# Gate products of the mixing layer in rounded parts, with GpSimd splitting tokens and weight pieces, and another rotation of the weight slots

## The chip, the cores and the metric

The kernel runs on one core of a Trainium2 chip. The metric is the device time of one execution in microseconds. The kernel before takes 1719.94 us (median of three runs, 1719.81 to 1720.07).

Five engines work side by side, each on its own list of instructions: TensorE (PE in the profile, its weight loads PEld), VectorE (DVE), ScalarE (ACT), GpSimd (POOL) and SyncE (SP), whose queue starts the weight transfers. They wait for one another through semaphores.

## The reference

A decoder trunk of two layers over 256 tokens of width 1024. What matters here:

```python
for layer in range(DEPTH):
    h = rmsnorm(x, mix_norm[layer])
    proj = h @ w_in[layer]                      # 1024 x 5560
    (..., gate_logits) = split(proj)            # the last 3 x 1024 columns are gates
    y_sb, y_nsa, y_mla = three attention mixers, each @ its w_o
    g = sigmoid(gate_logits + b_gate[layer]).reshape(B, S, 3, D)
    merged = g[:, :, 0] * y_sb + g[:, :, 1] * y_nsa + g[:, :, 2] * y_mla
    x = x + merged @ w_out[layer]
    h = rmsnorm(x, ffn_norm[layer])
    x = x + (swiglu(h) if layer % 2 == 0 else moe_swiglu(h))   # dense, then top 2 of 8 experts
```

All inputs and the output are float32.

## The kernel before

Tokens lie in two tiles of 128 (t = 0, 1), the width in eight blocks k of 128 rows. The input projection is cut into chunks of 512 columns: chunks 0 to 4 feed the mixers, chunks 5 to 10 are gates. A weight chunk of 2 MB goes into one of four slots of a ring in SBUF; SyncE's list fixes the order of the loads, and `weight_chunks` names the slot of each. A load waits until the slot's former tenant is used up (`chunk_free`).

A float32 product on TensorE is made in one of two ways. Plain: `mm` on float32 tiles (`project`). In rounded parts: each operand is split into a rounded high part of type fp32r and a remainder of the same type, and three products replace the plain one: high x high, remainder x high, high x remainder. Chunks 0 to 6 (`project_split`), the output projection and the feed-forward parts use rounded parts; ScalarE makes the high parts, VectorE the remainders. Chunk 7 and the late chunks 8 to 10 use plain products.

The late chunks are spread over the attention. Ten jobs of attention (two of the latent mixer, eight of the sparse one; the first token tile has 128 keys, the second 256) pass through 12 steps. In step s TensorE's list holds: scores of job s, then a share of the late gate products, then the values of job s-2, then the turn (transposes) of the probabilities of job s-1. VectorE in step s reads the scores and takes the row maxima of job s, then scales the probabilities of job s-1; ScalarE makes the exponentials of job s, copies the turned probabilities of job s-1 and the output of job s-2. `LATE_PRODUCTS` spreads the 48 late products (3 chunks, 2 token tiles, 8 blocks k) evenly over steps 0 to 10, one unit (chunk, tile) after another. A finished unit is read out of PSUM by `projection_out`, on ScalarE for t = 0 and on VectorE for t = 1; the units take PSUM banks 2 and 3 in turn.

Ahead of step 0 stands a chain that every engine shares: the compressed keys (`compress_hidden`, `compress_out`) whose inverse norm GpSimd computes (`ck_rstd`), a turn of them on TensorE (`kct`), the stick-breaking sums, their exponential on ScalarE, and the compressed attention on VectorE. GpSimd has nothing else to do between that norm and the norm ahead of the feed-forward part.

Behind step 11 come the gates' sigmoid on ScalarE, the output matrices of the mixers (`y`), the merge, and the output projection. Between layer 0 and layer 1 stands the load of layer 1's first chunk: ScalarE rounds its two halves first (`projection_rounded(0)` and `(1)`) and only then squares the residual for the norm (`residual_squares`), which GpSimd, VectorE and TensorE wait for.

Of the kernel before, what the change touches and what calls it, by code (L numbers as in the profile page):

```python
# [5 lines left out]
ALU = mybir.AluOpType  # L6
# [7 lines left out]
P = 128  # L14
# [35 lines left out]
LAG_TURN, LAG_PV = 1, 2  # L50
STEPS = len(JOBS) + LAG_PV

LATE_UNITS = [(c, t) for c in (8, 9, 10) for t in range(NT)]
LATE_STEPS = STEPS - 1
LATE_PRODUCTS = [[(unit, k) for n, (unit, k) in enumerate((u, k) for u in LATE_UNITS for k in range(KD))
                  if n * LATE_STEPS // (len(LATE_UNITS) * KD) == s] for s in range(STEPS)]
LATE_GATES = {s: unit for s, products in enumerate(LATE_PRODUCTS) for unit, k in products if k == KD - 1}
assert len(LATE_GATES) == len(LATE_UNITS)


def bank_uses():


    banks = {"turn": (0, 1), "proj": (2, 3), "score": (4, 5), "outp": (6, 7), "wide": (2, 3, 4, 5), "stick": (4, 5, 6, 7)}
    turns, count, plan = {kind: 0 for kind in banks}, [0] * 8, {}

    def use(kind, keys):
        for key in keys:
            b = banks[kind][turns[kind] % len(banks[kind])]
            assert key not in plan  # L70
            plan[key] = (b, count[b])
            turns[kind] += 1
            count[b] += 1

    for L in range(DEPTH):
        use("turn", [(L, "norm1", t, h) for t in range(NT) for h in range(2)])
        use("turn", [(L, "xt", t, b) for t in range(NT) for b in range(4)])
        use("turn", [(L, "mt", t, b) for t in range(NT) for b in range(2)] + [(L, "kct"), (L, "vrep")])
        for j, (kind, i, r) in enumerate(JOBS):
            if j == FIRST_SPARSE[i]:  # L80
                use("turn", [(L, "pc", i)])
            use("turn", [(L, "p", j, half) for half in range(2)])
# [5 lines left out]
        use("proj", [(L, "proj", *LATE_GATES[s]) for s in sorted(LATE_GATES)])  # L88
# [67 lines left out]
def trunk(nc, a, out):  # L156
# [5 lines left out]
    with ExitStack() as ctx:  # L162
        def sb(name, shape, dt=F32):
            return ctx.enter_context(nc.sbuf_tensor(name, shape, dt))
# [71 lines left out]
        out_hi = [w_hi[2][:, :], in_lo[1][:, :]]  # L236
        out_lo = [n_lo[:, :, :].rearrange("p k q -> p (k q)"), w_lo[2][:, :]]
        h_lo = m_lo
        ident = sb("ident", [P, P])
        tri_ge = sb("tri_ge", [P, P])  # L240
        ones = sb("ones", [P, P])
# [85 lines left out]
        v_done, a_done, g_done = sem("vector_done"), sem("scalar_done"), sem("gpsimd_done")  # L327
        setup_pe, setup_dve = sem("setup_pe"), sem("setup_dve")
        sq_ready, sums_ready, rstd_ready, xn_ready = sem("sq_ready"), sem("sums_ready"), sem("rstd_ready"), sem("xn_ready")
        head_sq, head_sums, head_rstd, heads_normed = sem("head_sq"), sem("head_sums"), sem("head_rstd"), sem("heads_normed")  # L330
        cmp_x_ready = sem("cmp_x_ready")
        mla_in, mla_rope_in, mla_sq, mla_sums, mla_rstd, mla_ready = (
# [118 lines left out]
        def _(sp):  # L451
# [3 lines left out]
            def chunk_free(key):  # L455

                L, kind = key[0], key[1]
                if kind == "in" and key[2] < SPLIT_CHUNKS:
                    sp.wait_ge(in_lo_ready, L * IN_HALVES + 2 * key[2] + 2)
                elif kind == "in":  # L460
                    bank_written(sp, (L, "proj", key[2], NT - 1))
# [117 lines left out]
        def _(pool):  # L579
# [48 lines left out]
            for L in range(DEPTH):  # L628
                residual_norm(2 * L)
                for t in range(NT):  # L630
                    pool.wait_ge(head_sums, NT * L + t + 1)
                    link(nc.gpsimd.tensor_tensor(sums[:, t, :], sums[:, t, :], inv_n[:, :], ALU.mult))
                    link(nc.gpsimd.tensor_scalar(sums[:, t, :], sums[:, t, :], 1.0, EPS, ALU.mult, ALU.add))
                    nc.gpsimd.tensor_tensor(sums[:, t, :], sums[:, t, :], mhalf[:, :], ALU.pow).then_inc(head_rstd, 1)
                for t in range(NT):
                    pool.wait_ge(mla_sums, NT * L + t + 1)
                    inverse_norm(msum[:, t, :], MQ, mla_rstd)
                pool.wait_ge(ck_sums, L + 1)
                inverse_norm(ksum[0:N_CMP, :], HD, ck_rstd)
                residual_norm(2 * L + 1)  # L640


# [29 lines left out]
        def _(act_e):  # L672
# [53 lines left out]
            def mixers(L):  # L726
# [78 lines left out]
                for t in range(NT):  # L805
                    for b in range(2):
                        key = (L, "mt", t, b)
                        read_out(key, mT[0:MQ, 4 * b:4 * b + 4, P * t:P * t + P],
                                 ps[0:MQ, bank(key), :].rearrange("p (j q) -> p j q", j=4))
                act_e.wait_ge(stick_t, L + 1)  # L810
                act(stick, stick, ACT.Exp).then_inc(stick_w, 1)
                for i in range(NT):
# [5 lines left out]
                for s in range(STEPS):  # L818
# [6 lines left out]
                    if s in LATE_GATES and LATE_GATES[s][1] == 0:  # L825
                        projection_out(L, *LATE_GATES[s])
# [203 lines left out]
        def _(dve):  # L1030
# [129 lines left out]
            def mixers(L):  # L1160
# [131 lines left out]
                for s in range(STEPS):  # L1292
# [7 lines left out]
                    if s in LATE_GATES and LATE_GATES[s][1] == 1:  # L1300
                        projection_out(L, *LATE_GATES[s])

                def output_remainder(j):
                    dve.wait_ge(out_hi_ready, 4 * L + j + 1)
# [366 lines left out]
        def _(pe):  # L1671
# [42 lines left out]
            def project(L, c, t, ks=range(KD)):  # L1714

                c0, w = CHUNKS[c]
                key = (L, "proj", c, t)
                if ks[0] == 0:
                    bank_taken_over(pe, key)
                    weights_landed(pe, (L, "in", c))  # L1720
                wv = slot_view(slot_of((L, "in", c)), KD, w)
                b = ps[:, bank(key), 0:w]
                for k in ks:
                    mm(b, hT[:, k, P * t:P * t + P], wv[:, k, :], start=(k == 0), stop=False)  # L1724
                if ks[-1] == KD - 1:
                    done(add_gate_bias(L, c, b), key)

            def add_gate_bias(L, c, b):
# [177 lines left out]
            def mixers(L):  # L1906
# [86 lines left out]
                for s in range(STEPS):  # L1993
                    late = LATE_PRODUCTS[s]
                    if s < len(JOBS):
                        job_scores(L, s)
                    for unit, k in late:
                        project(L, *unit, (k,))
# [334 lines left out]
```

## Time and profile before

| | |
|---|---|
| median of the runs | 1719.94 us |
| the profiled execution | 1720.95 us |
| its span | 1719.2 us |
| TensorE busy | 1681.7 us (98%) |
| VectorE / ScalarE busy | 1267.4 / 1003.7 us |
| GpSimd busy | 60.4 us |
| mean granted TensorE clock | 0.993 |

The span runs from the first to the last instruction; the profiled execution's own time has 1.75 us around it. Steps 0 to 11 of layer 0 lie from 145 to 219 us, those of layer 1 from 600 to 673 us. A busy TensorE is not one at its peak: matmuls are pipelined, and a row's duration overlaps with the next one's, so that the spacing of their starts gives the price of one. A plain float32 matmul leaves two records in the trace.

### The profile page before, as it was taken

Reading aid. Unit: us, or ns where it says so; the run is one execution under the profiler, and the core shown is the slowest. Engines: PE = TensorE matmul, PEld = TensorE weight load, DVE = VectorE, ACT = ScalarE, POOL = GpSimd, SP = SyncE. Lnnn points to the kernel's source line nnn. Section 1 sums busy time; section 2 is a strip of 40 time slices with the busy share of each in tenths; the row PEclk is TensorE's granted clock in tenths of the full one; section 3 lists DMA queues with packets and bytes.
Section 4 is the critical chain, followed back from the end, with each engine's and each line's share of the span. In section 5 each row is a group of like instructions: output and inputs, shape, how many; then the busy total and the mean of one; then the engine's idle time right before and its main releaser. Section 6 shows DMA issues by size and latency. Waiting matters only on the chain.

```text
span 1719.2 us, 18912 instructions
## 1 busy us (share of the span) xinstructions
PE 1681.7 (98%) x7764; PEld 1306.0 (76%) x7764; DVE 1267.4 (74%) x1138; ACT 1003.7 (58%) x925; POOL 60.4 (4%) x88
## 2 busy tenths in 40 slices
PE   9999999999899999989999999999999999999998
PEld 7766557888787655678888888888888888888886
DVE  5655546444456544678998988988988989989887
ACT  4433435343334345357777777777777777777774
POOL 1100000000001100000000000000000000000002
PEclk9999999999999999989999999999999999999999
DMA  9454236453344622679999999999999999999992
GB/s 311 164 175 150 67 122 247 170 195 123 138 154 162 225 67 99 241 278 388 356 376 383 360 378 386 360 382 376 363 389 376 363 388 368 375 382 357 383 373 99
DMA packets 205779, 475.09 MB, mean 276 GB/s; under 512 B 7131, under 2 KB 21057, under 8 KB 205688
## 3 DMA queue, kind: packets, MB, share of 16 engines
q1 hardware_dynamic: 201908, 462.76, 74.3%
q0 software_dynamic: 2624, 9.44, 1.5%
q10 hardware_dynamic: 1156, 1.61, 0.3%
q8 instruction: 64, 1.05, 0.2%
q14 instruction: 27, 0.22, 0.0%
HBM read 468.01 MB, written 5.79 MB: 276 GB/s over the span
## 4 chain that ended last, share of the span: by engine, by line
PE 88%; DVE 6%; ACT 2%; issue 1%; DMA 1%; POOL 1%; DVEq 0%; ACTq 0%
PE ps L2095 59%; PE ps L1724 7%; PE ps L1752 5%; PE ps L2026 3%; PE ps L1759 3%; DVE w_lo L1463 2%; PE ps L2124 1%; PE ps L2046 1%; ACT w_hi L940 1%; PE ps L1859 1%; PE ps L1803 1%; PE ps L1845 1%; PE ps L1892 1%; PE ps L2053 1%; DMA arena<-in_dense_w_gate_dram 0%
## 5 line engine op out<-in xcount | busy, mean ns | idle before, releaser
L1463 DVE TENSOR_TENSOR w_lo<-arena,w_hi 128x2048 fp32r<-128x2048 f32 (+1 forms) x366 | 828.7, 2274 | 177.7 <-ACT w_hi L940 176.8
L940 ACT CAST w_hi<-arena 128x2048 fp32r<-128x2048 f32 (+1 forms) x366 | 694.1, 1897 | 224.5 <-PE ps L2095 224.5
L2095 PE MATMUL ps<-w_hi,e_hi 128*128 128x512 f32 x896 | 356.7, 398 | 0.0
L2095 PE MATMUL ps<-w_hi,e_lo 128*128 128x512 f32 x896 | 351.0, 392 | 0.0
L2095 PE MATMUL ps<-w_lo,e_hi 128*128 128x512 f32 x896 | 241.4, 391 | 0.0
L2095 PEld LDWEIGHTS ps<-w_lo,e_hi 128*128 128x128 f32 x896 | 168.4, 188 | 37.0
L2095 PEld LDWEIGHTS ps<-w_hi,e_lo 128*128 128x128 f32 x896 | 168.6, 188 | 35.1
L2095 PEld LDWEIGHTS ps<-w_hi,e_hi 128*128 128x128 f32 x896 | 168.5, 188 | 34.8
L2095 PE MATMUL ps<-w_hi,a_hi 128*128 128x512 f32 x532 | 167.8, 397 | 3.0 <-DVE a_lo L1431 3.0
L2095 PE MATMUL ps<-w_hi,a_lo 128*128 128x512 f32 x532 | 165.5, 392 | 0.0
L2095 PE MATMUL ps<-w_lo,a_hi 128*128 128x512 f32 x532 | 142.2, 392 | 0.0
L2095 PEld LDWEIGHTS ps<-w_hi,a_hi 128*128 128x128 f32 x532 | 98.1, 188 | 26.4 <-DVE a_lo L1431 6.2
L1724 PE MATMUL ps<-arena,hT 128*128 128x512 f32 x256 | 117.3, 600 | 0.0
L2095 PEld LDWEIGHTS ps<-w_hi,a_lo 128*128 128x128 f32 x532 | 100.0, 188 | 22.3
L2095 PEld LDWEIGHTS ps<-w_lo,a_hi 128*128 128x128 f32 x532 | 100.0, 188 | 22.0
L917 ACT CAST a_hi<-ps 128x512 fp32r<-128x512 f32 (+1 forms) x68 | 39.1, 582 | 92.5 <-PE ps L2124 92.5
L685 ACT COPY arena<-ps 128x512 f32<-128x512 f32 (+3 forms) x70 | 34.4, 524 | 99.0 <-PE ps L1859 33.6
L1752 PE MATMUL ps<-in_hi,w_hi 128*128 128x512 f32 (+1 forms) x224 | 88.7, 396 | 0.2 <-DVE n_lo L1168 0.2
L1752 PE MATMUL ps<-in_hi,n_lo 128*128 128x512 f32 (+1 forms) x224 | 88.0, 393 | 0.0
L1724 PEld LDWEIGHTS ps<-arena,hT 128*128 128x128 f32 x256 | 46.8, 190 | 51.4 <-issue 49.5
L735 ACT CAST in_hi<-arena 128x2048 fp32r<-128x2048 f32 (+1 forms) x28 | 52.4, 1875 | 54.7 <-PE ps L1759 42.7
L2095 PE MATMUL ps<-w_hi,h_hi 128*128 128x512 f32 (+1 forms) x192 | 71.0, 376 | 0.6 <-DVE hT L1048 0.6
(342 smaller groups left out, 1760.0 us busy)
## 6 DMA issues: line engine op xcount, KB each, us to landing
arena<-in_moe_w_gate_dram SPq DMA_DIRECT2D x56, 2048.0 KB, 10.6
arena<-in_moe_w_up_dram SPq DMA_DIRECT2D x56, 2048.0 KB, 10.7
arena<-in_moe_w_down_dram SPq DMA_DIRECT2D x56, 2048.0 KB, 9.9
arena<-in_w_in_dram SPq DMA_DIRECT2D x19, 2048.0 KB, 8.0
arena<-in_dense_w_gate_dram SPq DMA_DIRECT2D x5, 2048.0 KB, 7.9
arena<-in_dense_w_up_dram SPq DMA_DIRECT2D x5, 2048.0 KB, 8.9
arena<-in_dense_w_down_dram SPq DMA_DIRECT2D x5, 2048.0 KB, 7.7
arena<-in_nsa_cmp_w_dram SPq DMA_DIRECT2D x4, 2048.0 KB, 8.8
```

Source lines behind the costliest of these rows:

```text
L685: nc.scalar.copy(dst, src).then_inc(bank_free[bank(key)], 1)
L735: nc.scalar.copy(in_hi[j % 2][:, 0:w], src).then_inc(in_hi_ready, 1)
L917: nc.scalar.copy(a_hi[:, t if T > 1 else u % 2, 0:w], ps[:, turn_bank(t), 0:w]).then_inc(a_hi_ready, 1)
L940: nc.scalar.copy(w_hi[q % SPLIT_BUFS][:, 0:w], src[:, w * half:w * half + w]).then_inc(hi_ready, 1)
L1463: V.tensor_tensor(w_lo[q % SPLIT_BUFS][:, 0:w], src[:, w * half:w * half + w], w_hi[q % SPLIT_BUFS][:, 0:w].bitcast(F32), ALU.subtract).th ...
L1724: mm(b, hT[:, k, P * t:P * t + P], wv[:, k, :], start=(k == 0), stop=False)
L1752: mm(ps[:, bank(keys[t]), 0:w], part[:, rows * half + k, P * t:P * t + P], wh[:, k, :], start=(half == 0 and k == 0 and n == 0), stop=False)
L1759: ins = mm(b, n_hi[:, rows * half + k, P * t:P * t + P], wl[:, k, :], start=False, stop=last)
L1803: ins = mm(ps[64 * kv:64 * kv + CMP_ROWS, bank(key), 0:256], cmp_tokens[:, kv, c:c + 8 * (CMP_ROWS - 1) + 1:8], w1[kv][:, c, :], start=(c ...
L1845: ins = mm(o, xT[g, 4 + r, P * i:P * i + P], xT[g, 8 + a_, 0:nk], start=True, stop=True)
L2026: ins = mm(ps[:, bank(key), :], yT[:, k, P * t:P * t + P], wo[k // 4][:, k % 4, 512 * h:512 * h + 512], start=(k == ks[0]), stop=(k == ks[ ...
L2095: ins = mm(out_, lhs, rhs, start=(opening and k == 0 and n == 0), stop=(closing and k == rows - 1 and n == len(which) - 1))
```

## The change

The late gate products are made in rounded parts.

- GpSimd splits the normalised tokens once chunk 7 has been computed: four pieces (two token tiles, two halves of k), each a rounding copy into `g_hi` and a subtraction that puts `g_lo` over the tokens. This stands in its list ahead of the compressed keys' norm.
- The 24 late weight pieces (3 chunks, 8 blocks k, 128 x 512 each) are split too. The high parts go to eight buffers `late_hi` in chunk 7's slot; the remainders `late_lo` lie over the weights themselves. ScalarE rounds the first eight pieces in two copies; GpSimd rounds the other sixteen, each once the piece eight places before it has been used, and makes all 24 remainders.
- TensorE's late work goes piece by piece: per piece, both token tiles, three products each. `LATE_SPLIT` gives steps 0 to 10 two pieces each, three in steps 8 and 9. Both units of a chunk now end in the same step (3, 7 and 10).
- The slots rotate differently. In layer 0 chunk 9 goes where chunk 10 went and the other way round; the mixers' output matrices follow into the slots of chunks 8 and 9, so that their loads wait for those chunks, and both halves of the output projection's matrix wait for chunk 10. In layer 1 the first chunk goes into the slot of the third last dense chunk and no longer into that of the last one.

```diff
+LATE_PIECES = [(c, k) for c in LATE_CHUNKS for k in range(KD)]
+PIECE_BUFS = KD
+LATE_SPLIT = [2] * 8 + [3, 3, 2, 0]
...
-        first, third = (0, 2) if L == 0 else (2, 0)
-        slots += [first, 1, third, first, 1, third, first] + [1, third, first, 3]
+        s0, s1, s2 = (0, 1, 2) if L == 0 else (0, 2, 1)
+        slots += [s0, s1, s2, s0, s1, s2, s0] + [s1, s2, s0, 3]
...
-        slots += [third, 3, 1] + [first, third, 3, 1]
+        slots += [s2, s1, 3] + [s2, s1, 3, s0]
...
-            slots += [(0, 2, 3, 1)[m % RING] for m in range(len(DENSE_CHUNKS))]
+            slots += [(2, 1, 3, 0)[m % RING] for m in range(len(DENSE_CHUNKS))]
...
+                for t in range(NT):
+                    bank_written(pool, (L, "proj", SPLIT_CHUNKS, t))
+                    for h in range(2):
+                        v = (slice(None), slice(4 * h, 4 * h + 4), slice(P * t, P * t + P))
+                        link(nc.gpsimd.tensor_copy(g_hi[t][h][:, :, :], hT[v]))
+                        nc.gpsimd.tensor_tensor(g_lo[v], hT[v], g_hi[t][h][:, :, :].bitcast(F32),
+                                                ALU.subtract).then_inc(g_lo_ready, 1)
                 pool.wait_ge(ck_sums, L + 1)
                 inverse_norm(ksum[0:N_CMP, :], HD, ck_rstd)
+                for n, (c_, k) in enumerate(LATE_PIECES):
...
+                    if n < PIECE_BUFS:
+                        pool.wait_ge(first_hi_ready, 2 * L + n // (PIECE_BUFS // 2) + 1)
+                    else:
...
+                        pool.wait_ge(late_used, PIECES * L + n + 1 - PIECE_BUFS)
+                        link(nc.gpsimd.tensor_copy(hi, piece))
+                    nc.gpsimd.tensor_tensor(late_lo[L][c_ - LATE_CHUNKS[0]][:, k, :], piece, hi.bitcast(F32),
+                                            ALU.subtract).then_inc(late_lo_ready, 1)
...
+                for half in range(2):
+                    v = slice(PIECE_BUFS // 2 * half, PIECE_BUFS // 2 * (half + 1))
+                    nc.scalar.copy(late_hi[L][:, v, :], slot_view(slot_of((L, "in", LATE_CHUNKS[0])), KD, 512)[:, v, :]
+                                   ).then_inc(first_hi_ready, 1)
...
+                mm(b, hi, w, start=(k == 0), stop=False)
+                mm(b, g_lo[:, k, P * t:P * t + P], w, start=False, stop=False)
+                ins = mm(b, hi, late_lo[L][c - LATE_CHUNKS[0]][:, k, :], start=False, stop=False)
```

GpSimd's list, at the compressed keys' norm of layer 0 (`ksum`). Before:

```order
L619 TENSOR_SCALAR msum<-msum 128x8
L621 TENSOR_TENSOR msum<-msum,mhalf 128x8
L619 TENSOR_SCALAR ksum<-ksum 15x2
L621 TENSOR_TENSOR ksum<-ksum,mhalf 15x2
L619 TENSOR_SCALAR ssum<-ssum 128x1
```

The same place after; `g_hi_68` to `g_hi_71` are the four quarters of the rounded tokens, `late_lo_75` and `late_lo_76` the remainders of chunks 8 and 9:

```order
L632 TENSOR_TENSOR msum<-msum,mhalf 128x8
L653 CAST g_hi_68<-hT 128x512
L654 TENSOR_TENSOR g_lo<-hT,g_hi_68 128x4x128
L653 CAST g_hi_69<-hT 128x512
L654 TENSOR_TENSOR g_lo<-hT,g_hi_69 128x4x128
L653 CAST g_hi_70<-hT 128x512
L654 TENSOR_TENSOR g_lo<-hT,g_hi_70 128x4x128
L653 CAST g_hi_71<-hT 128x512
L654 TENSOR_TENSOR g_lo<-hT,g_hi_71 128x4x128
L630 TENSOR_SCALAR ksum<-ksum 15x2
L632 TENSOR_TENSOR ksum<-ksum,mhalf 15x2
L667 TENSOR_TENSOR late_lo_75<-arena,late_hi_73 128x512 x8
```

Eight instructions now stand between the latent heads' norm (`msum`) and the compressed keys' norm, and 40 more follow it.

TensorE's list, step 2 of layer 0 and the scores of step 3 (L1845 scores, L1724 late product, L1885 values, L1859 turn). Before:

```order
L1845 MATMUL ps<-xT 128x128 x4
L1724 MATMUL ps<-arena,hT 128x512 x5
L1885 MATMUL ps<-arena,heads 64x128 x4
L1859 MATMUL ps<-ident,xT 128x128 x8
L1845 MATMUL ps<-xT 128x128 x4
```

After, from the second of the step's two pieces on:

```order
L1775 MATMUL ps<-late_hi_73,g_hi_69 128x512
L1776 MATMUL ps<-late_hi_73,g_lo 128x512
L1777 MATMUL ps<-late_lo_75,g_hi_69 128x512
L1775 MATMUL ps<-late_hi_73,g_hi_71 128x512
L1776 MATMUL ps<-late_hi_73,g_lo 128x512
L1777 MATMUL ps<-late_lo_75,g_hi_71 128x512
L1940 MATMUL ps<-arena,heads 64x128 x4
L1914 MATMUL ps<-ident,xT 128x128 x8
L1900 MATMUL ps<-xT 128x128 x4
```

Five plain products of the step have become twelve rounded ones, two pieces of six.

ScalarE's list, step 3 of layer 0 and the exponentials of step 4 (L880 exponentials, L685 copies out of PSUM). Before:

```order
L880 ACTIVATE heads,prob_sum<-heads,nmax 128x128 x4
L685 COPY arena<-ps 128x256 x2
L685 COPY yT<-ps 128x2x128
L880 ACTIVATE xT,prob_sum<-xT,nmax 128x128 x4
L685 COPY arena<-ps 128x256 x2
```

After:

```order
L916 ACTIVATE heads,prob_sum<-heads,nmax 128x128 x4
L714 COPY arena<-ps 128x256 x2
L714 COPY yT<-ps 128x2x128
L714 COPY arena<-ps 128x512
L916 ACTIVATE xT,prob_sum<-xT,nmax 128x128 x4
L714 COPY arena<-ps 128x256 x2
```

The read-out of a gate unit (128x512) now stands at the end of step 3, behind the copies of that step's turn, and both units of the chunk wait for a read-out in that step.

## Rows read from the trace of the kernel before

**Rows 1.** The page: the plain gate products' group; count, busy us, mean ns, idle before.

```profile
L1724 PE MATMUL ps<-arena,hT 128*128 128x512 f32 x256 | 117.3, 600 | 0.0
```

**Rows 2.** Windows: stretch, busy time of each engine, clock, DMA share; most steps.

```profile
150.00:200.00 50.00, 49.83 (x249) 26.94 (x248) 25.07 (x49) 20.96 (x82) 0.00 (x0) 1.00 0.27 85
```

**Rows 3.** The chain of waits: start, duration, what (us).

```profile
18.93 3.68 PE ps L1752 x16
...
147.05 4.29 PE ps L1724 x10
```

**Rows 4.** Timeline of TensorE, layer 0: start, duration, engine, line; idle in brackets.

```profile
151.18 1.89 PE L1842 MATMUL ps<-arena 96*128 96x256 f32 x8
...
171.11 3.70 PE L1724 MATMUL ps<-arena,hT 128*128 128x512 f32 x8
...
188.97 1.14 PE L1845 MATMUL ps<-xT 64*128 64x256 f32 x8
...
194.87 1.20 PE L1859 MATMUL ps<-ident,heads 128*128 128x128 f32 x8
...
197.07 4.56 PE L1724 MATMUL ps<-arena,hT 128*128 128x512 f32 x10
```

**Rows 5.** Timeline of VectorE, layer 0: scaled probabilities of jobs 0 and 6.

```profile
155.41 0.69 DVE L1405 TENSOR_TENSOR heads<-heads,prob_scale 128x512 f32<-128x512 f32 x1
...
193.13 1.22 DVE L1405 TENSOR_TENSOR heads<-heads,prob_scale 128x1024 f32<-128x1024 f32 x1
```

**Rows 6.** Timeline of ScalarE, layer 0.

```profile
141.27 1.48 ACT L811 ACTIVATE xn<-xn 128x1536 f32<-128x1536 f32 x1 [5.26 <-DVEq L1269]
...
170.84 0.38 ACT L685 COPY yT<-ps 128x256 f32<-128x256 f32 x1
...
183.52 0.62 ACT L685 COPY arena<-ps 128x512 f32<-128x512 f32 x1
...
196.59 0.27 ACT L685 COPY yT<-ps 128x128 f32<-128x128 f32 x1
```

**Rows 7.** Groups of GpSimd by form: count, busy us, mean ns.

```profile
L632 POOL TENSOR_TENSOR sums<-sums,inv_n 128x20 f32<-128x20 f32 x4 | 0.9, 229 | 137.4 <-DVE sums L1099 137.4
L599 POOL MEMSET stick_mask<- 128x384 f32 x1 | 0.4, 418 | 0.1
```

**Rows 8.** Timelines of VectorE and GpSimd around the compressed keys' norm, both layers.

```profile
129.42 0.69 DVE L1077 COPY arena<-ps 128x512 f32<-128x512 f32 x1 [5.15 <-PE ps L1731]
...
134.12 0.18 POOL L619 TENSOR_SCALAR ksum<-ksum 15x2 f32<-15x2 f32 x1 [24.88 <-DVE ksum L1249]
...
588.09 0.69 DVE L1077 COPY arena<-ps 128x512 f32<-128x512 f32 x1 [3.68 <-PE ps L1731]
...
590.21 0.18 POOL L619 TENSOR_SCALAR ksum<-ksum 15x2 f32<-15x2 f32 x1 [19.72 <-DVE ksum L1249]
```

**Rows 9.** Timelines of GpSimd and VectorE where both read SBUF.

```profile
75.33 3.54 POOL L634 TENSOR_TENSOR sums<-sums,mhalf 128x20 f32<-128x20 f32 x1
...
76.08 2.29 DVE L1181 TENSOR_TENSOR w_lo<-arena,in_hi 128x2048 fp32r<-128x2048 f32 x1 [1.44 <-ACT in_hi L735]
```

**Rows 10.** Timelines of VectorE and ScalarE between the layers.

```profile
439.58 3.43 DVE L1463 TENSOR_TENSOR w_lo<-arena,w_hi 128x2048 fp32r<-128x2048 f32 x2 [0.75 <-ACT w_hi L940]
...
464.71 1.28 DVE L1482 TENSOR_TENSOR x<-x,ps 128x512 f32<-128x512 f32 x2 [1.56 <-PE ps L2095]
...
457.50 0.76 ACT L917 CAST a_hi<-ps 128x256 fp32r<-128x256 f32 x2 [2.80 <-PE ps L2124]
463.75 3.71 ACT L735 CAST in_hi<-arena 128x2048 fp32r<-128x2048 f32 x2 [5.49 <-DMA arena<-in_w_in_dram]
468.41 1.04 ACT L709 ACTIVATE xn<-x 128x1024 f32<-128x1024 f32 x1
```

**Rows 11.** Windows: the clock ahead of step 0, layer 0, and between the layers.

```profile
142.00:146.00 4.00, 3.36 (x21) 2.49 (x21) 2.88 (x12) 1.78 (x5) 0.00 (x0) 0.66 1.07 240
...
474.00:476.00 2.00, 2.00 (x7) 1.61 (x6) 1.86 (x4) 1.24 (x2) 0.00 (x0) 0.50 0.00 0
```

More of the change, by code:

```diff
@@ L51 @@
 STEPS = len(JOBS) + LAG_PV
[L53 to L58, printed above, removed]
+LATE_CHUNKS = (8, 9, 10)
+LATE_PIECES = [(c, k) for c in LATE_CHUNKS for k in range(KD)]
+PIECES = len(LATE_PIECES)
+PIECE_BUFS = KD
+LATE_SPLIT = [2] * 8 + [3, 3, 2, 0]
+LATE_PRODUCTS = [[(sum(LATE_SPLIT[:s]) + n, t) for n in range(LATE_SPLIT[s]) for t in range(NT)] for s in range(STEPS)]
+LATE_GATES = [[(LATE_PIECES[n][0], t) for n, t in products if LATE_PIECES[n][1] == KD - 1] for products in LATE_PRODUCTS]
+assert sum(LATE_SPLIT) == PIECES and len(LATE_SPLIT) == STEPS
 def bank_uses():
@@ L87, in bank_uses @@
         use("proj", [(L, "proj", 7, 0), (L, "c1"), (L, "c1t"), (L, "proj", 7, 1), (L, "c2")])
-        use("proj", [(L, "proj", *LATE_GATES[s]) for s in sorted(LATE_GATES)])
+        use("proj", [(L, "proj", *unit) for units in LATE_GATES for unit in units])
         use("proj", [(L, "y", t, h, m) for t in range(NT) for h in range(2) for m in range(3)])
@@ L238, in trunk @@
         h_lo = m_lo
+        g_hi = [[rounded(f"g_hi{t}{h}", [P, KD // 2, P], PROJ0 + t * IN_COLS + c0) for h, c0 in ((0, SBQ), (1, NQ))]
+                for t in range(NT)]
+        g_lo = nc.alloc_sbuf_tensor_at("g_lo", [P, KD, SEQ], F32R, offset=hT_at)
+        late_hi = [rounded(f"late_hi{L}", [P, PIECE_BUFS, 512], slot_no[L, "in", 7] * SLOT) for L in range(DEPTH)]
+        late_lo = [[rounded(f"late_lo{L}{c}", [P, KD, 512], slot_no[L, "in", c] * SLOT) for c in LATE_CHUNKS]
+                   for L in range(DEPTH)]
         ident = sb("ident", [P, P])
@@ L329, in trunk @@
         sq_ready, sums_ready, rstd_ready, xn_ready = sem("sq_ready"), sem("sums_ready"), sem("rstd_ready"), sem("xn_ready")
+        g_lo_ready, late_lo_ready, late_used = sem("g_lo_ready"), sem("late_lo_ready"), sem("late_used")
+        first_hi_ready = sem("first_hi_ready")
         head_sq, head_sums, head_rstd, heads_normed = sem("head_sq"), sem("head_sums"), sem("head_rstd"), sem("heads_normed")
@@ L460, in chunk_free @@
                 elif kind == "in":
-                    bank_written(sp, (L, "proj", key[2], NT - 1))
+                    bank_written(sp, (L, "proj", LATE_CHUNKS[-1] if key[2] == SPLIT_CHUNKS else key[2], NT - 1))
                 elif kind in ("small", "w1"):
@@ L824, in mixers @@
                         job_out(L, s - LAG_PV)
-                    if s in LATE_GATES and LATE_GATES[s][1] == 0:
-                        projection_out(L, *LATE_GATES[s])
+                    for c_, t in LATE_GATES[s]:
+                        if t == 0:
+                            projection_out(L, c_, t)
                 for t in range(NT):
@@ L1299, in mixers @@
                             compressed_turned(L, i)
-                    if s in LATE_GATES and LATE_GATES[s][1] == 1:
-                        projection_out(L, *LATE_GATES[s])
+                    for c_, t in LATE_GATES[s]:
+                        if t == 1:
+                            projection_out(L, c_, t)
                 def output_remainder(j):
@@ L1712, in turned_output, with project, late_product @@
                     turn_residual((L, "norm2", t, h), t, h, x)
-            def project(L, c, t, ks=range(KD)):
+            def project(L, c, t):
                 c0, w = CHUNKS[c]
                 key = (L, "proj", c, t)
-                if ks[0] == 0:
-                    bank_taken_over(pe, key)
-                    weights_landed(pe, (L, "in", c))
+                bank_taken_over(pe, key)
+                weights_landed(pe, (L, "in", c))
                 wv = slot_view(slot_of((L, "in", c)), KD, w)
                 b = ps[:, bank(key), 0:w]
-                for k in ks:
+                for k in range(KD):
                     mm(b, hT[:, k, P * t:P * t + P], wv[:, k, :], start=(k == 0), stop=False)
-                if ks[-1] == KD - 1:
+                done(add_gate_bias(L, c, b), key)
+            def late_product(L, n, t):
+                c, k = LATE_PIECES[n]
+                key = (L, "proj", c, t)
+                if k == 0:
+                    bank_taken_over(pe, key)
+                if n == 0:
+                    pe.wait_ge(g_lo_ready, 2 * NT * L + 2 * t + 2)
+                if t == 0:
+                    pe.wait_ge(late_lo_ready, PIECES * L + n + 1)
+                b = ps[:, bank(key), :]
+                hi, w = g_hi[t][k // 4][:, k % 4, :], late_hi[L][:, n % PIECE_BUFS, :]
+                mm(b, hi, w, start=(k == 0), stop=False)
+                mm(b, g_lo[:, k, P * t:P * t + P], w, start=False, stop=False)
+                ins = mm(b, hi, late_lo[L][c - LATE_CHUNKS[0]][:, k, :], start=False, stop=False)
+                if t == NT - 1:
+                    ins.then_inc(late_used, 1)
+                if k == KD - 1:
                     done(add_gate_bias(L, c, b), key)
@@ L1996, in mixers @@
                         job_scores(L, s)
-                    for unit, k in late:
-                        project(L, *unit, (k,))
+                    for n, t in late:
+                        late_product(L, n, t)
                     if 0 <= s - LAG_PV < len(JOBS):
```

5 lines of the change are left out of this document (added).

## The prediction

> **What bounds the kernel now.** I read the page first: TensorE is busy for nearly the whole span, and the plain gate products have a group of their own with 256 records, two per product, so 128 products and 117.3 us [rows 1]. 96 of them are the late ones. Then a table of windows over the steps: in 150 to 200 us of layer 0 TensorE is busy for 49.83 of 50 us at full clock, GpSimd not at all, VectorE and ScalarE for half [rows 2]. So in the steps TensorE's own work sets the time, and a product made cheaper there shortens them until another engine is late. Then the timelines of TensorE, VectorE and ScalarE through two or three steps, to see how late the others could come [rows 4 to 6]; then the two places outside the steps which the change touches: the compressed keys' norm [rows 8] and the start of layer 1 [rows 10].
>
> **The late products.** Ten records, five plain products, take 4.29 us of the chain, 0.858 us each; sixteen rounded products of the same shape take 3.68 us, 0.230 us each [rows 3]. Per (piece, tile) one plain product gives way to three rounded ones: 0.858 becomes 0.690. 96 times 0.168 is 16.1 us off TensorE's list, 8.1 a layer. The twelve bias products stay.
>
> **What is given back in the steps.** (a) Step 1: before, its scores start at 151.18 and job 0's scaled probabilities end at 155.41 + 0.69 = 156.1, 4.9 us later [rows 4, 5]. TensorE will now reach that turn 1.7 (scores; the row's 1.89 overlaps the next) + 12 x 0.230 = 4.5 us after the start and wait about 0.5 us. (b) Step 7 is close to this too: the scaled probabilities end at 193.13 + 1.22 = 194.35, TensorE came at 194.87 [rows 4, 5], and will come 4 x 0.858 - 12 x 0.230 less a bias product, 0.23, so 0.4 us earlier: no wait, but no slack. Step 6 is alike; 0.1 us for both. (c) The read-out of a unit with t = 0 now stands behind the turn's copies in ScalarE's list, and the next chunk wants the same bank in the next step. In step 3 the copies end at 170.84 + 0.38 = 171.2; a read-out takes 0.62 (the row of 183.52), so 171.8, where TensorE starts the late work at 171.1 [rows 4, 6]: 0.75 us of wait. Likewise in step 8: 196.59 + 0.27 + 0.6 = 197.5 against 197.07, 0.4 us. Both engines' times move together when a step shortens, so I keep these differences. Sum of (a) to (c): 1.75 us a layer, 3.5 us.
>
> **GpSimd's prices.** The trace has no wide copy or subtraction of GpSimd. A memset of 384 columns takes 0.418 us, a 20-column product 0.229 us [rows 7]: about 0.2 us and, by the memset, some 0.83 ns a column for one stream. I take 0.2 + 512 x 0.83 ns = 0.63 us for a copy and, reading two inputs in turn, 0.2 + 2 x 0.43 = 1.07 us for a subtraction, with 0.08 us between linked ones. As bounds I take 0.56 us for either (the memset stretched to 512 columns) and 2.29 us (what VectorE takes for four times the columns, rows 9). The Trainium skill's "GPSIMD Engine Reference", section "Elementwise — side-by-side cycle accounting", gives 4497 ns for a subtraction-like instruction of 2048 columns; a quarter of the length is an estimate of 1.2 us, by which the sum below would be 0.4 us longer.
>
> A layer's pieces then cost 8 x 1.15 + 16 x 1.86 = 39 us. GpSimd starts them when ScalarE has rounded the first half, and ScalarE does that while it idles for 5.26 us ahead of its exponential at 141.27 [rows 6]; two casts of 1.9 us (as the two of 3.71 in rows 10) fit. From about 138 us on, 39 us of work stand against 65 us until step 10 needs its last piece, and the buffers let GpSimd run four steps ahead: hidden, at these prices.
>
> **The compressed keys' norm.** GpSimd now splits token tile 1 ahead of it. It can begin when chunk 7's second unit is done, at 129.42 in layer 0 and 588.09 in layer 1 (VectorE's read-out starts there), and takes 2 x (0.71 + 1.15) = 3.7 us: to 133.1 and 591.8. The norm started at 134.12 and 590.21 [rows 8]. Nothing is lost in layer 0, 1.6 us in layer 1, where TensorE, VectorE and ScalarE wait in turn on what follows: I book 1.5 us. In layer 0 TensorE idled about as long at this place and its mean granted clock was 0.66 at 142 to 146, so partly at 1.2 instead of 2.4 GHz [rows 11]; if layer 1 now does the same, the small products ahead of step 0 cost 1.4 us more. I book half, 0.7 us. Token tile 0's split at 112 to 116 us lies under chunk 7's products.
>
> **The port that GpSimd and VectorE share.** GpSimd will read SBUF through most of the steps. In the trace the one overlap is a GpSimd instruction of 3.54 us from 75.33, inside which VectorE's two-input subtraction ran its normal 2.29 us [rows 9]: no cost. But that GpSimd instruction moves 20 columns. The Trainium skill's "SBUF — State Buffer", section "Who interferes with whom", speaks against the change: a VectorE instruction with two SBUF inputs and a GpSimd instruction that reads SBUF block each other fully, for the whole instruction. The row disagrees as far as it reaches; by the rule the sum would be 3 us longer than mine, by the row 3 us shorter. For the bound from above I let each of VectorE's two-input instructions wait half a subtraction, 0.53 us: six small ones ahead of step 0 (3.2 us late, about 2 us of it on TensorE once steps 0 and 1 are shorter) and the scalings in the two or three steps without slack (1 us): 3 us a layer, 6 us. Zero and 6; as the row moves too little to decide, I take 3 us.
>
> **The start of layer 1.** Before, ScalarE has rounded its last part of the dense layer at 457.50 + 0.76 = 458.3, then idles 5.49 us for layer 1's first chunk, rounds both halves to 467.5, and squares tile 1 from 468.41 [rows 10]. That chunk's load had waited for the last dense chunk. Its new slot is that of the third last, whose second remainder is the first of the pair from 439.58, so free by 442 [rows 10]: the load lands long before 458. ScalarE then rounds from 458.3 to 462.0 and squares tile 1 when VectorE's last residual sum, 464.71 + 1.28 = 466.0, is there: 2.4 us earlier than before, and so does all that follows. I count -2.4 us and no clock: TensorE idles less here, but may still fall to half clock as before (0.50 at 474, rows 11).
>
> **Other loads.** Chunk 9's load now waits for the compressed keys' second product as chunk 10's did; the mixers' output matrices and both halves of the output projection's load later, the last ones from step 10 on, some 10 us before ScalarE rounds them. I cost these at nothing; if that cover were gone, a 2 MB load late by some us would stand in the open.
>
> **The sum.** -16.1 + 3.5 + 1.5 + 0.7 + 3.0 - 2.4 = -9.8 us on the profiled execution's 1720.95 us: 1711.15. The median of the runs lies 1.0 us lower, so 1710.1 us, 0.57% faster. A measurement of this kernel can tell about 0.2% (3.4 us) from no change.
>
> **Rivals.**
> 1. The shared port blocks fully (the bound of 6 us above): 1713.1 us. For it: half of VectorE's work ahead of step 0 has two inputs. Against: rows 9.
> 2. The steps are set by the loop scores, VectorE, ScalarE, turn and not by TensorE: then they keep their length, and -2.4 + 1.5 + 0.7 leave 1719.7 us, no change. For it: step 7's slack of 0.5 us. Against: the 49.83 of 50 us, and steps 2 to 5, whose jobs have 128 keys and where VectorE idles for some us.
> 3. The slower side: GpSimd is the bound. It decides from 65/39 = 1.67 times my prices. At twice, still below the upper bound of a subtraction: the pieces end at 140 + 78 = 218 against 214.5, where the late work ended before: +3.5 in layer 0; in layer 1 the token split takes 7.4 us and holds the norm up by 5.3 us besides: +9. With -2.4 and +0.7 that is 1730.7 us. For it: nothing in the trace shows such an instruction. Against: the slope of rows 7.
> 4. Better: no port cost (-3.0), the read-outs' and step 1's waits halved (-1.7), and TensorE at full clock where layer 1 starts: eight products of 0.43 instead of 0.23 us and the turns ahead, -2.0. That gives 1703.4 us.
>
> **How the numbers follow.** Forecast 0.48 (its own range 1706 to 1713), rival 1 0.15, rival 2 0.10, rival 3 0.12, rival 4 0.15. Faster by over 0.2% (under 1716.5): the forecast, 1 and 4, 0.78. Within: rival 2, 0.10. Slower: rival 3, 0.12. The range runs from 1702.5, below rival 4, to 1719.5: it leaves out rival 3 and about half of rival 2.
>
> **What would show it.** In the profile after: three groups of late products at starts 0.23 us apart; steps 0 to 11 some 6 us shorter in each layer; waits of TensorE in steps 4 and 8 on ScalarE's read-out, in step 1 on VectorE; GpSimd's copies near 0.6 and subtractions near 1.1 us; the norm of layer 1 held up by 1.6 us; layer 1's first load starting near 442 us less what layer 0 has gained. Two-input instructions of VectorE longer than before beside GpSimd's would show the port. TensorE waiting on GpSimd's remainders would prove the forecast wrong, and so would steps of unchanged length.

## The result, and the profile after

The changed kernel takes 1715.88 us (median of ten runs, 1714.25 to 1719.55) against 1719.83 for the kernel before in the same comparison: a ratio of 0.9983 over all runs (0.9977 by the two medians), 95% interval 0.9975 to 0.9991. It is faster, but by 4 us where 9.8 were forecast, and the time lies inside the forecast's whole range and outside its own (1706 to 1713). The profiled execution took 1716.71 us with a span of 1715.0; the span before was 1719.2.

The products did what was forecast. The timeline of TensorE in step 0 of layer 0 (start, duration, engine, line; idle time and what ended it in brackets) has the three kinds 0.23 us apart, where a plain product took 0.858 [rows 3]:

```profile
147.73 0.39 PE L1775 MATMUL ps<-late_hi,g_hi 128*128 128x512 f32 x1
147.96 0.39 PE L1776 MATMUL ps<-late_hi,g_lo 128*128 128x512 f32 x1
148.19 0.40 PE L1777 MATMUL ps<-late_lo,g_hi 128*128 128x512 f32 x1
```

GpSimd is not the bound. Its two late groups over both layers (count, busy us, mean ns, idle before) are what [rows 7] were to price; undisturbed, a copy takes 0.61 us (forecast 0.63) and a subtraction 1.27 (1.07):

```profile
L667 POOL TENSOR_TENSOR late_lo<-arena,late_hi 128x512 fp32r<-128x512 f32 x48 | 67.0, 1409 | 6.3 <-ACT late_hi L843 3.7
L666 POOL CAST late_hi<-arena 128x512 fp32r<-128x512 f32 x32 | 20.8, 649 | 22.2 <-PE ps L1777 22.2
```

What is new are TensorE's waits. The same timeline, layer 0, those rows with idle time that the kernel before did not have at that place [rows 2, 4]; in order: scores of step 0, turn in step 1, first product in step 4, turns in steps 6 and 7, first product in step 8:

```profile
146.07 1.13 PE L1897 MATMUL ps<-arena 96*128 96x128 f32 x8 [1.53 <-DVE arena L1314]
...
156.07 0.66 PE L1914 MATMUL ps<-ident,heads 128*128 128x128 f32 x4 [1.25 <-DVE heads L1442]
...
169.37 0.50 PE L1775 MATMUL ps<-late_hi,g_hi 128*128 128x512 f32 x1 [0.58 <-ACT arena L714]
...
184.69 0.66 PE L1914 MATMUL ps<-ident,arena 128*128 128x128 f32 x4 [1.00 <-DVE arena L1442]
...
191.74 1.09 PE L1914 MATMUL ps<-ident,heads 128*128 128x128 f32 x8 [0.84 <-DVE heads L1442]
...
194.28 0.50 PE L1775 MATMUL ps<-late_hi,g_hi 128*128 128x512 f32 x1 [0.38 <-ACT arena L714]
```

Four of the six end on VectorE; the first waits for a row of VectorE (L1314) that stands right behind the 1.30 us below. VectorE's timeline at these places, behind it GpSimd's at three of them, and last VectorE's in the kernel before:

```profile
142.39 0.77 DVE L1319 TENSOR_TENSOR arena<-arena,cmax 128x120 f32<-128x120 f32 x1
...
144.35 1.30 DVE L1326 TENSOR_TENSOR arena<-arena,csum 128x120 f32<-128x120 f32 x1
...
154.37 1.64 DVE L1442 TENSOR_TENSOR heads<-heads,prob_scale 128x512 f32<-128x512 f32 x1
...
182.74 0.82 DVE L1440 TENSOR_TENSOR prob_scale<-prob_scale,ngate 128x4 f32<-128x4 f32 x1
```

```profile
138.05 10.02 POOL L667 TENSOR_TENSOR late_lo<-arena,late_hi 128x512 fp32r<-128x512 f32 x8 [2.81 <-ACT late_hi L843]
...
154.19 1.28 POOL L667 TENSOR_TENSOR late_lo<-arena,late_hi 128x512 fp32r<-128x512 f32 x1
155.40 1.08 POOL L666 CAST late_hi<-arena 128x512 fp32r<-128x512 f32 x1
...
182.26 1.28 POOL L667 TENSOR_TENSOR late_lo<-arena,late_hi 128x512 fp32r<-128x512 f32 x1
```

```profile
142.22 0.28 DVE L1283 TENSOR_TENSOR arena<-arena,cmax 128x120 f32<-128x120 f32 x1
...
143.79 0.28 DVE L1290 TENSOR_TENSOR arena<-arena,csum 128x120 f32<-128x120 f32 x1
...
186.85 0.16 DVE L1403 TENSOR_TENSOR prob_scale<-prob_scale,ngate 128x4 f32<-128x4 f32 x1
```

Ahead of step 0 the first eight subtractions of GpSimd follow one another for 10 us, and the two 128x120 instructions, 0.28 us long before, take 0.77 and 1.30 beside them. The scaling of job 0 took 0.69 us before [rows 5] and takes 1.64: it starts 0.18 us behind a subtraction of GpSimd and ends 0.54 us after that one's end at 155.47. The product of 128x4, 0.16 us long before, takes 0.82 and ends where the subtraction from 182.26 does. It goes the other way round too: the copy from 155.40 has to sit out VectorE's scaling, 1.08 instead of 0.61 us.

In layer 1 the compressed keys' norm waits for the split of token tile 1, as the order of GpSimd's list has it. GpSimd's timeline (its norm started 2.23 us behind the second product of the compressed keys before, now 4.13), then TensorE's, then a window with the clock in the third column from the end:

```profile
584.66 1.26 POOL L654 TENSOR_TENSOR g_lo<-hT,g_hi 128x512 fp32r<-128x512 f32 x1
586.00 0.18 POOL L630 TENSOR_SCALAR ksum<-ksum 15x2 f32<-15x2 f32 x1
```

```profile
587.41 0.20 PE L2010 MATMUL ps<-ident,arena 15*128 15x15 f32 x1 [2.10 <-DVE arena L1288]
```

```profile
588.00:592.00 4.00, 4.00 (x16) 3.59 (x17) 1.24 (x3) 1.58 (x1) 4.00 (x4) 0.57 1.05 391
```

TensorE idles 2.10 us and then gets a mean granted clock of 0.57, mostly 1.2 of 2.4 GHz.

Stages, in us, between the starts of rows in TensorE's timeline: A is from the second product of the compressed keys to the scores of step 0, B from there to the first product of y, C from that to layer 1's first product. The median of the runs is in the last column, the kernel before in that comparison behind the stroke.

| run | A, layer 0 | B, layer 0 | C | A, layer 1 | B, layer 1 | median / before |
|---|---|---|---|---|---|---|
| before | 13.33 | 74.39 | 254.40 | 12.38 | 73.69 | |
| changed kernel | 14.01 | 70.72 | 251.37 | 16.44 | 70.41 | 1715.88 / 1719.83 |
| slots_only | 12.61 | 73.70 | 252.87 | 13.13 | 74.38 | 1717.58 / 1719.81 |
| zero_lo | 13.17 | 68.29 | 251.52 | 15.45 | 67.41 | 1708.12 / 1719.81 |
| copy_lo | 13.66 | 68.05 | 253.07 | 15.48 | 67.61 | 1710.70 / 1718.97 |
| gated | 12.59 | 67.56 | 251.51 | 13.82 | 67.58 | 1706.40 / 1718.97 |
| norm_first | 16.38 | 70.75 | 251.56 | 13.75 | 71.75 | 1717.94 / 1719.81 |
| norm_l1 | 14.01 | 70.70 | 251.38 | 13.77 | 72.39 | 1715.44 / 1718.97 |
| readout_first | 14.01 | 69.61 | 252.88 | 16.44 | 69.27 | 1715.37 / 1719.81 |
| all_three | 13.29 | 67.42 | 251.40 | 12.39 | 66.61 | 1704.00 / 1718.97 |
| all_four | 12.60 | 66.59 | 252.98 | 13.21 | 67.31 | 1703.52 / 1720.13 |

Each row is one profile, and the clock scatters at the border of A and B. Where it stayed at 1.00, A of layer 0 took 12.6 us (slots_only, gated, all_four); where it fell, to 0.90 to 0.94 over A, it took 13.2 to 13.7 (before, all_three, zero_lo, copy_lo), and the steps behind it 0.4 to 0.9 us more than those of the other layer. In the changed kernel's profile it stayed at 1.00 there, so the +0.68 of its A hides part of what A lost.

### The profile page after: what moved, and what is told of

Read it like the earlier page. It is cut to its first block, busy times and chain, and to the rows that moved or that the text cites. A ratio compares the mean times of both kernels' runs of the same rounds, so it can differ in the third digit from the quotient of the medians.

```text
span 1715.0 us, 19206 instructions
## 1 busy us (share of the span) xinstructions
PE 1666.8 (97%) x7860; PEld 1321.9 (77%) x7860; DVE 1284.4 (75%) x1138; ACT 1011.1 (59%) x929; POOL 164.7 (10%) x184
## 4 chain that ended last, share of the span: by engine, by line
PE 85%; DVE 9%; ACT 2%; issue 2%; DMA 1%; POOL 1%; DVEq 0%; ACTq 0%
PE ps L2150 60%; PE ps L1807 5%; PE ps L2081 3%; PE ps L1814 3%; DVE w_lo L1500 2%; PE ps L1760 2%; PE ps L2179 2%; PE ps L1775 1%; PE ps L1777 1%; PE ps L1776 1%; ACT w_hi L976 1%; PE ps L1914 1%; PE ps L1858 1%; PE ps L2101 1%; PE ps L1947 1%
## 5 line engine op out<-in xcount | busy, mean ns | idle before, releaser
L2150 PE MATMUL ps<-w_hi,m_lo 128*128 128x512 f32 (+1 forms) x192 | 70.6, 374 | 0.0
L667 POOL TENSOR_TENSOR late_lo<-arena,late_hi 128x512 fp32r<-128x512 f32 x48 | 67.0, 1409 | 6.3 <-ACT late_hi L843 3.7
```

The costliest lines, as they stand in the source:

```text
L667: nc.gpsimd.tensor_tensor(late_lo[L][c_ - LATE_CHUNKS[0]][:, k, :], piece, hi.bitcast(F32), ALU.subtract).then_inc(late_lo_ready, 1)
L2150: ins = mm(out_, lhs, rhs, start=(opening and k == 0 and n == 0), stop=(closing and k == rows - 1 and n == len(which) - 1))
```

## The experiments

**zero_lo: remainders that read nothing.**

```diff
-                    nc.gpsimd.tensor_tensor(late_lo[...][:, k, :], piece, hi.bitcast(F32), ALU.subtract).then_inc(...)
+                    nc.gpsimd.memset(late_lo[...][:, k, :].bitcast(F32), 0.0).then_inc(...)
```

> The changed kernel with GpSimd's 24 remainders of a layer written as zeros: an instruction of the same tile that writes SBUF and reads nothing of it, so the late products lack the remainders of the weights. Theory (the port): VectorE's instructions with two inputs in SBUF no longer stand still behind GpSimd. The 128x120 multiplication ahead of step 0 falls from 1.30 to about 0.3 us, the scalings in steps 1, 6 and 7 of layer 0 end 0.7 to 1.0 us sooner, TensorE's waits there (1.53 ahead of step 0, 1.25, 1.00, 0.84) fall to 0, 0.3, 0 and 0.1 us; some 3.5 us a layer, 7 us in all: about 1709 us. Rival (the loop of scores, VectorE, ScalarE and turn has no slack left): the waits in steps 1, 6 and 7 stay within 0.3 us, the time is 1714 to 1716 us.

1708.12 us, ratio 0.9933 (0.9919 to 0.9947). Steps 2.43 and 3.00 us shorter than in the changed kernel, the stretch ahead of them 0.84 and 0.99: 7.3 us, although this profile lost some clock in layer 0 (0.94 over A, 0.89 over the first 8 us of the steps; 1.00 in the changed kernel's). The timelines of VectorE and GpSimd in step 1:

```profile
154.08 0.69 DVE L1441 TENSOR_TENSOR heads<-heads,prob_scale 128x512 f32<-128x512 f32 x1
```

```profile
153.87 0.53 POOL L667 MEMSET late_lo<- 128x512 f32 x1
```

Here GpSimd is at work for another 0.32 us when the scaling starts, on a write alone, and the scaling runs its normal 0.69 us. The waits of TensorE for VectorE from 140 to 214 us, in total, times and longest, are down to these two:

```profile
PE ps L1913 <- DVE heads L1441: 0.3, 1, 0.3
PE ps L1913 <- DVE xT L1446: 0.2, 1, 0.2
```

The loop of scores, VectorE, ScalarE and turn has its slack when GpSimd stays off VectorE's path; that rival falls.

**copy_lo: remainders that read, but briefly.** The same place with `nc.gpsimd.tensor_copy(late_lo[...][:, k, :], piece)`.

> The changed kernel with GpSimd's 24 remainders of a layer made by a rounding copy (0.61 us where undisturbed; the zeros took 0.53), so the late products multiply the weights' rounded values in place of the remainders. It differs from the run with zeros in that GpSimd now reads SBUF, for about the same time. Theory (it is the reading that stops VectorE): VectorE's instructions with two inputs in SBUF wait again, up to 0.6 us each; the 128x120 multiplication ahead of step 0 takes 0.4 to 0.9 us, steps 0 to 11 of layer 0 take 69 to 70 us (68.29 with zeros, 70.72 with subtractions); time 1710 to 1713 us. Rival (GpSimd's long subtraction did it, by time or by writing): no difference from the run with zeros, 1708 us, steps 68.3 us.

1710.70 us, ratio 0.9943 (0.993 to 0.9956; with zeros 0.9919 to 0.9947). The late products lack the weights' remainders and add the rounded weights a second time. The steps took 68.05 and 67.61 us, near those with zeros and not the 69 to 70 expected: by the stages the rival is right. Of the 3.4 us between the two profiled executions 1.55 are in C, by the clock. The timelines show why the steps are short. The first eight copies are all but over when the compressed attention's multiplications of 128x120 start (0.17 us left), so these kept their 0.28 us (0.30 at most); where a copy does meet the scaling of step 1, VectorE

```profile
154.13 0.95 DVE L1441 TENSOR_TENSOR heads<-heads,prob_scale 128x512 f32<-128x512 f32 x1
```

stands behind GpSimd

```profile
153.93 0.62 POOL L667 CAST late_lo<-arena 128x512 fp32r<-128x512 f32 x1
```

for 0.26 us, with 0.42 us of the copy left, and TensorE waits 0.57 us for it instead of 0.30; beside zeros at the same place it did not stand at all. Layer 1 repeats both, 0.94 us beside the copy and 0.69 beside the zeros. So reading is what stops VectorE, but a short reading cost a step 0.27 us, and the larger losses need long readings, well placed for harm.

**gated: the same work at another time.**

```diff
+                    if n == 2:
+                        pool.wait_ge(cmp_p, NT * L + NT)
+                    if n >= PIECE_BUFS and n % 2 == 0:
+                        pool.wait_ge(probs_ready, len(JOBS) * L + n // 2 - 3)
```

> The changed kernel with GpSimd's remainders put between VectorE's two-input instructions by waits: pieces 2 to 7 wait for the end of the compressed attention, each later pair for the scaling of the job four steps before its use. GpSimd does all the work it did. Theory (the port, and only where the two meet): steps 0 to 11 take 68 to 69 us in layer 0 and 67 to 68.5 in layer 1, no wait of TensorE for the first scores of step 0 above 0.3 us; time 1708 to 1710 us. Rival (GpSimd has no room for that): TensorE waits for remainders, over 0.5 us in several steps, time above 1713 us.

1706.40 us, ratio 0.9932 (0.9919 to 0.9944), 9.5 us below the changed kernel's median (8.6 beside the kernels before of either comparison), with all of GpSimd's instructions kept. TensorE waits for no remainder. In step 7 VectorE's scaling has its normal length and GpSimd starts behind it:

```profile
185.76 1.22 DVE L1446 TENSOR_TENSOR heads<-heads,prob_scale 128x1024 f32<-128x1024 f32 x1
```

```profile
187.05 0.61 POOL L670 CAST late_hi<-arena 128x512 fp32r<-128x512 f32 x1 [2.13 <-DVE heads L1446]
```

In three early steps the two still meet, in step 1 since pieces 2 to 7 keep GpSimd busy until 154.5; TensorE waits 0.48 us there, 0.30 with zeros. GpSimd's wait also takes its subtractions out of the compressed attention: A is 1.4 us shorter in layer 0 and 2.6 in layer 1. In layer 1, 0.99 of that is the port by zero_lo, and the other 1.6 the clock, which stayed up in this profile (1.00 over A; 0.90 in the changed kernel's): that part of the 9.5 us is not the port.

**norm_first, norm_l1: the norm ahead of tile 1's split**, in both layers or in layer 1 alone (the wait for `ck_sums` and `inverse_norm` moved into the loop over `t`, ahead of t = 1).

> The changed kernel with the compressed keys' norm ahead of GpSimd's split of token tile 1. Theory (that split holds the norm up, and the idle time ahead of it takes TensorE's clock down): in layer 1 from the second product of the compressed keys to the scores of step 0 it takes 13 to 14 us and no longer 16.44; of the 4.06 us that this stretch grew by, 1.9 are the late norm and 1.0 to 1.4 the half clock; the time falls by 2.5 to 3.3 us to about 1713. Rival (the split only moves its harm): GpSimd's remainders start 4 us later and collide with VectorE's compressed attention and steps 0 and 1, the time falls by less than 1 us.

> The changed kernel with the compressed keys' norm ahead of the split of token tile 1 in layer 1 only. From the run with both layers: layer 1 takes 13.7 us from the second product of the compressed keys to step 0 (16.44 in the changed kernel) and 71.7 us for its steps (70.41), layer 0 stays: 1.4 us less, about 1714.5 us. Rival: the gain in front of the steps is lost in them, time 1715.5 to 1716.5 us.

With both layers edited, stretch A of layer 1 falls from 16.44 to 13.75 us, as expected. In layer 0 it grows by 2.37, and in layer 1 the steps grow by 1.34; the median is 1717.94, ratio 0.9991 (0.9982 to 1.0). The rival holds: the split only moves its harm. VectorE's timeline of norm_first in layer 0 shows whom it meets now, the multiplication right behind the norm, 0.27 us long in the changed kernel:

```profile
135.82 1.31 DVE L1289 TENSOR_TENSOR arena<-arena,ksum 15x128 f32<-15x128 f32 x1
```

TensorE waits 1.94 us for it where it waited 0.89, and its granted clock over A is 0.81 instead of 1.00.

In layer 1 alone: A is 13.77 us, but the steps take 72.39, their first at a granted clock of 0.63, as the rival had it: the median is 1715.44, ratio 0.9978 (0.997 to 0.9987), not to be told from the changed kernel.

**readout_first: the read-out ahead of the turned copies** (the loop over `LATE_GATES[s]` in ScalarE's list stands ahead of `job_turned`).

> The changed kernel with ScalarE's read-out of a gate unit ahead of the step's turned copies and no longer behind them. Theory (TensorE's waits of 0.58 us in step 4 and 0.38 in step 8 are for that read-out alone): both are gone in both layers, the time falls by about 1.9 us to 1714. Rival (the copies then end 0.6 us later and TensorE waits for them in the values of the next step): the waits come back there, the time stays within 0.5 us.

TensorE's table of waits from 140 to 217 us (us in total, times, longest) has lost those of 0.58 and 0.38 us; those for VectorE stand as they were, two turns with 2.1 us in the first row:

```profile
PE ps L1914 <- DVE heads L1442: 2.1, 2, 1.3
PE ps L1897 <- DVE arena L1314: 1.5, 1, 1.5
PE ps L1914 <- DVE arena L1442: 1.0, 1, 1.0
```

The steps are 1.1 us shorter in each layer. The median, 1715.37 (ratio 0.9971, 0.996 to 0.9982), falls by 0.5 us, and C is 1.5 us longer in its profile; the next run shows what that is.

**slots_only: the rotation in the kernel before** (the new slots and chunk 9's later load, plain products).

> The kernel before with the new rotation of the slots and its load waits alone; all gate products stay plain. Theory (the start of layer 1 is a gain of its own): layer 1's first product starts 2.4 to 3.5 us earlier against the first product of y in layer 0 than the 254.39 us of before, and the steps keep their 74.4 and 73.7 us; the time falls by about 3 us to 1717. Rival (the later loads of the output matrices give it back): the output projections wait for their weights, the time is 1719 to 1720 us.

1717.58 us, ratio 0.9985 (0.9976 to 0.9994). C is 1.53 us shorter in its profile, where the changed kernel had 3.03. The windows of slots_only at the end of layer 0

```profile
456.00:460.00 4.00, 3.08 (x11) 2.29 (x11) 0.82 (x2) 3.95 (x4) 0.00 (x0) 0.80 0.98 371
460.00:464.00 4.00, 4.00 (x15) 3.21 (x14) 1.28 (x2) 1.14 (x2) 0.00 (x0) 0.78 0.38 142
```

show a clock partly at half, and the same place of the changed kernel does not:

```profile
456.00:460.00 4.00, 4.00 (x18) 3.24 (x19) 0.99 (x2) 3.01 (x2) 0.00 (x0) 1.00 1.00 379
```

Over all profiles with the new rotation C has two values: 251.4 to 251.6 us where the clock stays up there (six of them), 252.9 to 253.1 where it falls (four). TensorE has just waited 0.58 and 0.92 us in either case. At full clock the rotation is worth 3.0 us in C. The rival of a loss by later loads is not seen in C or in layer 0.

**all_three and all_four.** The gate, the read-outs and the norm of layer 1 together; then, in layer 1, the output projection's last two quarters ahead of the experts' first half on ScalarE and VectorE.

> The changed kernel with the gated remainders, ScalarE's read-out ahead of the turned copies, and the norm ahead of tile 1's split in layer 1. If the three terms are apart from one another: about 7 us for the port, 1.9 for the read-outs, 3 for the norm and the half clock behind it: 1703 to 1705 us. Rival (the parts share one slack, the loop of scores, VectorE, ScalarE and turn): 1707 to 1709 us, no better than the gated run alone.

> The run with the three edits together and, in layer 1 alone, the third and fourth quarter of the output projection's matrix rounded and split ahead of the first expert's first half. Theory (in the output projection of layer 1 TensorE waits 0.54 to 0.56 us for a remainder that stands behind the late first load of the experts on ScalarE's and VectorE's lists): that wait goes, from the first product of y to the experts' first table load it takes 76.2 us (76.79 before the edit): about 1703.4 us. Rival (the experts' part then starts later by as much): 1704 us, no change.

all_three takes 1704.00 us, ratio 0.991 (0.9895 to 0.9924), faster than both kernels. With the gate, the norm ahead of the split pays: A in layer 1 is 12.39 us, B 66.61. This is the time expected, but not by the terms expected: the gate alone gave 9.5 us instead of 7, with the clock of layer 1 in it, and the other two edits 2.4 us on top of it (gated has 1706.40) instead of 4.9. TensorE's table of waits in the steps of layer 1, in full:

```profile
PE ps L1955 <- ACT arena L722: 0.9, 1, 0.9
PE ps L1922 <- DVE xT L1450: 0.5, 1, 0.5
PE ps L2089 <- issue: 0.4, 1, 0.4
PE ps L1922 <- DVE xT L1455: 0.2, 1, 0.2
```

All but the second stood there before the change. all_four takes 1703.52, ratio 0.9903 (0.9886 to 0.9919), not to be told from all_three: the wait for the remainder is gone, and the same stretch has a new one behind it, for VectorE's residual sum:

```profile
708.90 1.26 PE L1751 MATMUL ps<-ident,x 128*128 128x128 f32 x8 [1.06 <-DVE x L1393]
```

## Why the prediction was wrong

The forecast's terms beside what the profiles give, on the profiled executions (1716.71 against 1720.95, -4.24 us in all):

| term | forecast | measured | from |
|---|---|---|---|
| products less the waits (a) to (c) | -12.6 | -12.4 | B of zero_lo against before |
| shared port | +3.0 (0 to 6) | +7.3 | A and B, changed kernel less zero_lo |
| norm and clock, layer 1 | +2.2 | +3.1 | A of layer 1, +4.06, less the port's 0.99 |
| start of layer 1 | -2.4 | -3.0 | C |
| all else | 0 | +0.8 | the rest |

The port's 7.3 us is the smaller figure, as zero_lo's profile had lost clock in layer 0 and the changed kernel's had not. An estimate with full clock on both sides takes A of layer 0 from gated (12.59) and B of both layers from zero_lo's layer 1 (67.41): 8.7 us. The kernel before had lost clock at the same place; its layer 1 against zero_lo's (73.69 and 67.41) makes the first row -12.6. In "the rest", 1.1 us come behind the first product of y in layer 1, and the other stretches take 0.3 off.

**The step that failed is the port's price.** The mechanism was named, as rival 1, but the forecast took half of the bound of 6 us, and even the bound was below what came. Ahead of step 0 it was wide enough: 2 us a layer allowed, 0.84 (1.4 at full clock) and 0.99 measured. In the steps it allowed 1 us a layer, and 2.43 (3.3 at full clock) and 3.00 came. Two choices made it so. The bound let a VectorE instruction wait for half a subtraction on average; in fact it waits for nearly all that is left of one, 1.02 us at 144.35 and 0.95 at 154.37, on instructions that are themselves 0.28 and 0.69 us long, and even the 128x4 products stand. And the meeting is no accident to be averaged over: GpSimd is released by the end of a late piece's products, and VectorE's scaling comes at about that point of a step, so they met in steps 1, 2, 3, 5, 6 and 7 of both layers, and in steps 1, 6 and 7 TensorE waited. Rows 9, from which the lower bound of zero came, have a GpSimd instruction of 20 columns; they gave no price for one of 512.

By the rule of the Trainium skill that the prediction weighed at half ("SBUF — State Buffer", "Who interferes with whom"), a VectorE instruction with two SBUF inputs contends with a GpSimd instruction that reads SBUF and not with one that only writes it. The trace agrees: 0.95 us beside the copy, 0.69 beside the zeros.

**What held.** The price of the products and the read-outs' waits (0.75 and 0.4 forecast, 0.58 and 0.38 measured), step 1's (0.5; 0.3 without the port), and the slack of steps 6 and 7 (no wait without the port). GpSimd's prices were close enough that rival 3 had no ground, though not by the rows named: rows 7 give (0.418 - 0.2) / 384 = 0.57 ns a column and not 0.83, and by that a copy would have been 0.49 us; that 0.63 came near the 0.61 measured is luck as far as the rows go. The Trainium skill's "GPSIMD Engine Reference", "Elementwise — side-by-side cycle accounting", by whose figure a subtraction was estimated at 1.2 us, is nearer to the 1.27 measured than the prediction's own 1.07. Rival 2 needed a loop without slack, and zero_lo shows the slack.

**Sizes off.** The norm of layer 1 came 1.9 us later; at full clock that cost 1.4 (A of layer 1 in gated, 13.82, against all_three, 12.39), near the 1.5 booked. The half clock behind it, booked at half of 1.4, cost 1.6. Layer 0, from whose clock it was read, kept 1.00 over A this time. The start of layer 1 gave 0.6 us more. "Other loads" at nothing was 0.6 us short: in layer 1 TensorE waits for a remainder of the output projection that stands on ScalarE behind the experts' first load,

```profile
713.03 1.21 PE L2108 MATMUL ps<-n_lo,m_hi 128*128 128x512 f32 x4 [0.56 <-DVE n_lo L1342]
```

and all_four shows that moving it does not bring that back. What else lies in the last row of the table stays open.

## What to carry over

Work given to an idle GpSimd is not free if VectorE has instructions with two inputs in SBUF: find where in each step the two will meet, and price each meeting at the rest of GpSimd's instruction, on VectorE's path to whoever waits. The remedy is a wait that starts GpSimd behind VectorE's instruction; here it gave back more than the change had won (9.5 us, 1.6 of them by its profile the clock, against 4). An order that frees one wait (the norm ahead of the split) is worth only as much as what the moved work meets next.

## What the runs showed of the hardware

A GpSimd instruction that only writes SBUF (zeros of 128x512, 0.53 us) left VectorE's two-input instruction at 0.69 us; a copy of nearly the same length that reads SBUF made it 0.95, a subtraction 1.64. Where GpSimd's copy or subtraction of 512 columns came first, VectorE's instruction grew by what was left of it less some 0.15 us: by 0.95 with 1.10 left (154.37), by 0.66 with 0.80 left (182.74), by 0.26 with 0.42 left (copy_lo). VectorE's instructions with one input did not grow: the reduction of 128x120 at 143.53, amid the subtractions, kept its 0.28 us. [Rows 9], with 20 columns on GpSimd, show no such wait, with 2.8 us of the instruction left; why is not shown. The wait is mutual: GpSimd's copies grew from 0.61 to 1.08 us.

And kernels with the same instructions in C had a C of 251.4 or of 253.0 us, by whether TensorE's granted clock fell behind the same two waits of 0.58 and 0.92 us: 1.5 us of scatter from one place, over a third of what this change gained. The start of the steps is a second such place, worth 1.4 us in the kernel before (A and B of layer 0: 87.72; slots_only, 86.31).
